# Six own-token weight units placed in the back steps of the first six heads instead of the last level chain

## The edit

The back steps below step 21, which are steps 9, 11, 13, 15, 17 and 19, take four own-token units instead of three. Everything else follows from that: the 32 steps of mixer A and the eight of B take 135 units instead of 129, the stream's order of transfers follows the steps, and `LEFT` becomes 1 instead of 7. Group "bv" begins in step 27 instead of step 29 and ends in step 32 instead of step 34. No product, transfer or byte is added or removed.

```diff
@@ -105,7 +105,7 @@
     back = (k - B_TILES) % 2
     if G_STEP <= k < G_STEP + G_STEPS:
         return 4 + back
-    return 3
+    return 3 + (back and k < G_STEP)
```

## What the kernel has to compute

```python
h = rms_norm(x, norm_g) * (1 + scale) + shift              # scale, shift, gate = silu(c) @ w_ada + b_ada
a_q, a_i, a_ff, a_fb, a_g, b_q, b_k, b_v, b_rf, b_rb, b_g, m_a, m_b = split(h @ w_in)
o_a = bidirectional_scan(a_q, 1 - f_f, 1 - f_b, a_i, log(f_f), log(f_b), context_state)   # 16 heads
o_b = bidirectional_scan(b_q * 256**-0.5, b_k, b_k, b_v, lf_bf, lf_bb, context_state)     # 4 heads
o_a = group_rms(o_a) * a_norm_g * silu(a_g)
o_b = group_rms(o_b) * b_norm_g * silu(b_g)
y = sigmoid(m_a) * (o_a @ w_pa) + sigmoid(m_b) * (o_b @ w_pb)
out = rms_norm(x + gate * (y @ w_out), final_norm_g)
```

## The kernel as it stood

| | |
|---|---|
| median of 3 runs | 896.29 us (894.16 to 898.68) |
| profiled execution, its own time | 888.85 us |
| its span, slowest core (all cores 867.8 to 887.3) | 887.3 us |
| TensorE busy, share of the span | 804.4 us, 91% |
| VectorE busy | 423.3 us, 48% |
| ScalarE busy | 258.0 us, 29% |
| moved by DMA | 277.45 MB, 313 GB/s over the span |
| chain that ended last | PE 78%, DMA 8%, DVE 5%, ACT 3% |

### Profiler output for the unedited kernel

One profiled execution on the slowest core, in us unless ns is written; L12 is line 12 of the kernel. 1 busy time (PEld: TensorE's weight loads), 2 busy tenths in 40 slices (PEclk: granted clock), 3 DMA queues, 4 the chain that ended last, 5 costly groups with the idle time before them and its releaser, 6 DMA issues.

```text
span 887.3 us, 15770 instructions; the slowest of 8 cores (867.8 to 887.3 us)
## 1 busy us (share of the span) xinstructions
PE 804.4 (91%) x5709; PEld 558.2 (63%) x5709; DVE 423.3 (48%) x972; ACT 258.0 (29%) x420; POOL 58.2 (7%) x64
## 2 busy tenths in 40 slices
PE   0769999888899999999999999999999978999784
PEld 0437666544576777768777777777778745777220
DVE  1233453446758678776544435434466555222001
ACT  4534232276766112121223222221233211110100
POOL 3000010022212000000000000000000044000000
PEclk9979999989988888889999999999999987888775
DMA  8999999899977797889999999998999999999995
GB/s 260 344 345 340 330 331 335 290 333 341 342 266 242 245 303 258 256 272 300 342 345 340 293 311 327 346 344 294 326 335 347 309 301 338 347 340 330 332 345 183
DMA packets 39211, 277.45 MB, mean 313 GB/s; under 512 B 4752, under 2 KB 5088, under 8 KB 5856
## 3 DMA queue, kind: packets, MB, share of 16 engines
q1 hardware_dynamic: 37728, 272.91, 91.8%
q0 software_dynamic: 1264, 3.53, 1.2%
q10 hardware_dynamic: 144, 0.02, 0.0%
HBM read 276.17 MB, written 0.26 MB: 312 GB/s over the span
## 4 chain that ended last, share of the span: by engine, by line
PE 78%; DMA 8%; DVE 5%; ACT 3%; issue 2%; DVEq 2%; ACTq 1%; POOL 0%; SPq 0%; POOLq 0%
PE bank L722 14%; PE bank L924 12%; PE bank L925 12%; PE bank L926 12%; DMA raw_late<-weights 4%; PE bank L907 3%; PE bank L709 3%; PE bank L908 3%; PE bank L909 3%; DMA xs<-tokens 2%; PE bank L757 2%; PE bank L700 2%; DMA raw<-weights 2%; PE bank L747 2%; PE bank L742 2%
## 5 line engine op out<-in xcount | busy, mean ns | idle before, releaser
L924 PE MATMUL bank<-h_hi,w_hi 128*128 128x512 f32 (+1 forms) x512 | 195.1, 381 | 0.0
L925 PE MATMUL bank<-h_lo,w_hi 128*128 128x512 f32 (+1 forms) x512 | 191.9, 375 | 0.0
L926 PE MATMUL bank<-h_hi,w_lo 128*128 128x512 f32 (+1 forms) x512 | 191.9, 375 | 0.0
L1055 ACT ACTIVATE w_hi<-raw 128x1024 fp32r<-128x1024 f32 x78 | 82.3, 1057 | 274.1 <-PE bank L926 195.9
L1304 DVE TENSOR_TENSOR w_lo<-raw,w_hi 128x1024 fp32r<-128x1024 f32 x78 | 94.8, 1223 | 130.8 <-ACT w_hi L1055 130.4
L924 PEld LDWEIGHTS bank<-h_hi,w_hi 128*128 128x128 f32 x512 | 101.9, 199 | 13.7 <-issue 3.8
L926 PEld LDWEIGHTS bank<-h_hi,w_lo 128*128 128x128 f32 x512 | 101.3, 198 | 10.6
L925 PEld LDWEIGHTS bank<-h_lo,w_hi 128*128 128x128 f32 x512 | 101.4, 198 | 9.9
L722 PE MATMUL bank<-raw,h_own 128*32 128x512 f32 x576 | 71.9, 620 | 0.5 <-DMA raw<-weights 0.5
L709 PE MATMUL bank<-raw,small 128*32 128x256 f32 x512 | 35.2, 413 | 32.2 <-DMA raw<-weights 32.2
L907 PE MATMUL bank<-h_hi,w_hi 128*128 128x512 f32 x128 | 54.3, 424 | 0.0
(11 more groups left out here) (268 smaller groups left out, 1038.1 us busy)
## 6 DMA issues: line engine op xcount, KB each, us to landing
raw<-weights SPq DMA_DIRECT2D x211, 1024.0 KB, 13.6
b_state<-weights SPq DMA_DIRECT2D x24, 1024.0 KB, 15.3
raw_late<-weights SPq DMA_DIRECT2D x17, 1024.0 KB, 22.5
xs<-tokens SPq DMA_DIRECT2D x4, 1024.0 KB, 13.8
a_state<-weights SPq DMA_DIRECT2D x4, 1024.0 KB, 20.1
e_state<-rows POOLq DMA_DIRECT2D x5, 256.0 KB, 8.1
e_state<-level_masks_b POOLq DMA_DIRECT2D x1, 448.0 KB, 7.4
b_state<-decay_weights POOLq DMA_DIRECT2D x6, 64.0 KB, 10.6
```

Of the source, the lines that this page charges most:

```text
L924: pe.matmul(dst, hi, h_hi[:, kt, first_slot:SLOTS], start=kt == 0, stop=False)
L925: pe.matmul(dst, hi, h_lo[:, kt, first_slot:SLOTS], start=False, stop=False)
L926: mm = pe.matmul(dst, lo, h_hi[:, kt, first_slot:SLOTS], start=False, stop=kt == KT - 1)
L1055: act.activation(w_hi[half][:, :], w[:, half * (UNIT // 2):(half + 1) * (UNIT // 2)], ACT.Copy).then_inc(hi_done, 1)
```

## Expected

TensorE was taken to bound the head steps, the weight stream the end. TensorE lost about 2 us; the stream's 18 us, less later chain start and cap, put the last weights 7 us earlier: 889 us, between 879 and 898.

## Timing with the edit

New time over old: 0.9883, so faster.

| | before | changed |
|---|---|---|
| median of 6 executions each | 895.57 us (894.16 to 898.68) | 885.8 us (883.24 to 886.73) |
| ratio, 95% interval | | 0.9883 (0.9859 to 0.9906) |
| span of the profiled execution | 887.3 us | 884.8 us |
| mean granted clock of its slowest core | 0.904 | 0.922 |

The change makes the kernel 9.8 us faster. The profiled execution of before that stands ahead of the prediction was a short one (888.85 us, where the six timed ones begin at 894.16), so the two traces taken alone would show only 2.5 us.

What follows compares the result with a forecast made beforehand.

Steps and rivals of the forecast that it cites:

- TensorE bounds the head steps, the stream the end: TensorE busy all 40 us from 370 to 410, stream at 284 GB/s; at the end, stream at 348 GB/s.
- the strongest way to a slower kernel: From step 17 on TensorE runs out of weights; steps lose 12 us, about 902 us; slower by over 0.5%: 0.12.
- the lead at the chain: At the level chain, the stream's slot-set lead over TensorE, which should stand six transfers further, 18 us.
- The price on TensorE: Six more units cost about 6.5 us in the main loop, some 4 us return in the level chain: loss about 2.
- The 4 us back: Level chain, six units fewer: TensorE fills 10 us where VectorE has 5.55 us of work, so some 4 us return.
- The stream's gain: From the level chain to the end: six transfers, 18 us, against a 6 us later chain start and a cap; gain 7.
- The cap: At the end: about 20 slots serve it, so at least 12 transfers of 3.0 us come after "pa" begins.
- The sum: After "pa" begins at 829.41: 2 us later start, 36 us of transfers, some 2 us landing; stated near 871, not 878.2.
- The stated 889 us: Whole kernel: predicted time, between 879 and 898; faster by over 0.5% with 0.62, within 0.5% with 0.26.

Runs made afterwards that it cites:

- three early units: The kernel before with a fourth unit only in steps 9, 11 and 13: 873.42 us against 880.27 on chip A, 888.65 against 896.96 on chip B.
- three late ones: The kernel before with a fourth unit only in steps 15, 17 and 19: 890.74 us against 895.52 on chip B.

## Looking back

### Why the prediction was right

**The main cause.** Behind the last head the kernel is bound by the weight stream, and the change leaves six transfers fewer to come there. In two ordinary executions on one chip the time from VectorE's first operation on the last head's keys to the last "out" unit fell from 158.2 us to 142.1 us on the slowest core of each, while that operation came only 5.3 us later (726.3 to 731.6). The difference is 10.8 us, and 9.8 us were measured. In that time the stream moved 52.0 MB before and 45.8 MB after the change; the 6.3 MB between them are the six transfers. With three units moved instead of six the stretch was 149 us, about half way. With three quarters of the six units' products left out of the level chain and their transfers kept, the time stayed as it was (ratio 1.004, 0.999 to 1.009; on the other chip, where the traced cores had the high clock), so it is the transfers and not TensorE's work that counted there. The granted clock is no rival on these two cores: 0.82 from 290 to 410 and 0.85 from 410 to 470 in both.

The page "HBM Reference" of the Trainium skill, section "Specifications (TRN2)", gives each core of a pair about 358 GB/s when both stream. The traces agree roughly: the saturated windows have 341 to 348 GB/s. By the page six transfers would be an estimated 17.6 us, where 348 GB/s makes them 18.

**TensorE bounds the head steps, the stream the end.** Right for the cores that set the time. At a granted clock of 0.82, which most of them have in these steps, TensorE was busy 120 of 120 us from 290 to 410 while the stream had 263 GB/s, and the stream took up most of the moved bytes there. It was wrong for the cores at full clock: their stream ran at 339 GB/s from 410 to 470 before the change already, and steps 17 to 22 grew from 71.5 to 78.6 us. With three quarters of the moved units' matmul work left out they took 79.5 us, so this is waiting for weights. It is the first half of what the prediction gave as the strongest way to a slower kernel, transfers that arrive later than TensorE wants them from step 17 on. The second half, that the lead at the chain is lost with it, did not happen: there too the end stretch fell, from 156.1 to 141.0 us. On the chip of the result these cores mostly have 15 us or more to spare before they become the slowest, so their loss does not show in the time. The change still wins something on them: the median span of the cores with a mean clock of 0.945 or more was 869.6 us before and 865.9 us after.

**The price on TensorE: 6.5 us in the steps, 4 back in the level chain.** The 6.5 us were right. On the two cores above the last head came 5.3 us later, and as a mean over all traced low-clock cores 6.6 us (724.1 to 730.7). The 4 us back were not: from the last head to the beginning of "pa" it took 99.9 us before and 98.3 us after, 1.6 us less. That term moved only the beginning of "pa", and the stream, not TensorE, set the end.

**The stream's gain: 18 us less a cap, so that the last weights land 7 us earlier.** This is the term that was mis-sized, on the safe side. The last weights landed 10.8 us earlier (884.5 to 873.7) and the end stretch got 16.1 us shorter, where the prediction's own numbers (7 us earlier after a chain that starts 6 us later) make it 13. The cap was that about 20 slots serve the end, so that at least 12 transfers have to come after "pa" begins; it would have let the last weights land some 38 us after that moment. They came 43.9 us after (829.88 to 873.73), with the DMA engines busy for a share of 0.97 from 805 to 874. So the cap was not what held the end, and the sum without it, 18 less 6 or 12 us, is nearer to what was measured. What is missing from the full worth of the six transfers is the lower mean rate: 6.3 MB at 329 GB/s are 19.1 us, and 45.8 MB at 322 instead of 329 GB/s take 3.0 us more, which leaves 16.1. Most of that is lost in the level chain, where SyncE waited 9.2 us for a slot that VectorE's part of the chain still occupied (2.1 us before); from 730 to 760 the stream moved 288 instead of 325 GB/s.

**The sum has a slip.** 829.41 + 2 + 36 + 2 is 869.4 and not 871, which would have been a gain of 8.9 us. The stated 889 us thus holds two errors that point the same way, the cap and the slip, and one that points the other way, the 4 us back. That it came out within 3.2 us of the measured time is in part luck; that the kernel got faster, and by the stream, is not.

**The baseline of the sum** was a short execution in which the granted clock rose to 1.00 at about 410; in ordinary ones the slow cores have 0.85 on average from 410 to 470. The sum was a difference and so hardly depends on it, but it makes the two first traces poor witnesses: they differ by 2.5 us in span and the kernels by 9.8.

**What stays open.** Which core gets the low clock in an execution, and when it is let go, was not tested. The changed kernel was not timed on the chip where before takes 880 us. There the slowest core often has a high clock, and the changed kernel with three quarters of the moved units' matmul work left out took 880.04 us beside 880.27 us (ratio 0.9977, 0.9941 to 1.0013). So the change may be worth next to nothing on such a chip, while moving only the three early units won 0.9% on both (ratio 0.9907 and 0.9914). Three early units alone win 8.3 us on the chip of the result, three late ones alone 4.8 us by the medians, six 9.8 us; where the best number lies was not tried.

### What to carry to other kernels

Where the last stage is bound by a stream of weights, its length goes with the number of transfers that are still to come when it begins, and consuming work earlier, in a stage in which the stream waits for slots, shortens it by nearly one transfer's time for each (here 16.1 us for six, 2.7 us each). The price is what the earlier stage gets longer by, here 5 to 7 us. Look for that room in the windows of the core that sets the time: from 410 to 470 in the same execution a core at full clock had none (339 GB/s), while the slowest core had 293. Which core sets the time can differ from chip to chip. Two traces of a kernel whose cores draw different clocks have to be compared core by core at the same clock before a few microseconds are believed.

### What was not expected of the hardware

The granted clock differed between cores of one program in one execution: 0.82 from 290 to 410 on core 1 and 1.00 on core 5 of the kernel before. The 1.00 is the 2.4 GHz level, and the 0.82 lies between that and 1.2 GHz. TensorE was busy in all of that stretch on core 1 and in 119.55 of 120 us on core 5. In that execution cores 0 and 1 (mean 0.919 and 0.918) were low and cores 2 and 3 (0.955 and 0.947) high, so the cores went by twos. The Trainium skill, page "TensorE: Matmul & The Clock Gate", section "Seeing it yourself", states a peak-current limiter at 13/16 of the clock that takes a whole die. The 0.81 agrees with its 13/16; that it takes the whole die does not agree with cores 0 to 3 here, and the measurement decides.

The same kernel took 880 us on one chip and 895 us on another. The end stretch was nearly the same on both (158 to 162 and 155 to 159 us). What differed was the low clock in the head steps: such a core needs 225 us from step 8 to step 22 (145.0 + 79.9), one at the full clock 201 (129.6 + 71.5). On the second chip every execution of before had such cores, on the first only about half. That is not all of it: the executions with low-clock cores took about 884 us on the first chip and 896 us on the second, and why was not traced.
